# Latent attention: the query projection for two heads at a time, one token half per step

**Profile.** How to read it: one execution, slowest core, us unless ns; L and a number is a source line. 1 busy time by engine, 2 the same in 40 slices (tenths; PEclk the granted TensorE clock), 3 DMA queues, 4 the chain that set the end, 5 groups by cost and what they waited for, 6 DMA issues and landing times.

```text
span 1240.0 us, 18559 instructions
## 1 busy us (share of the span) xinstructions
PE 1226.5 (99%) x7013; PEld 1063.4 (86%) x7013; DVE 967.7 (78%) x1218; ACT 703.3 (57%) x1061; POOL 135.4 (11%) x249
## 2 busy tenths in 40 slices
PE   8999999999999999999999999999999999999998
PEld 7989888888778989998889888888888998888887
DVE  5867999977885798898788688997685898676654
ACT  6555555556465555555677566555564243755552
POOL 5000000010000211111133201120010010000000
PEclk9999999999999999999999999999999999999999
DMA  9746777665562798893132448997456587386540
GB/s 325 236 153 219 241 248 239 223 198 182 184 204 68 236 331 309 314 334 115 55 122 69 137 170 291 392 391 262 170 200 208 171 309 267 123 292 211 179 160 34
DMA packets 153649, 265.77 MB, mean 214 GB/s; under 512 B 6092, under 2 KB 110480, under 8 KB 153584
## 3 DMA queue, kind: packets, MB, share of 16 engines
q1 hardware_dynamic: 134560, 204.75, 48.8%
q0 software_dynamic: 18544, 59.65, 13.7%
q10 hardware_dynamic: 480, 0.49, 0.1%
HBM read 263.78 MB, written 1.08 MB: 214 GB/s over the span
## 4 chain that ended last, share of the span: by engine, by line
PE 87%; DVE 8%; ACT 2%; issue 2%; POOL 1%; DMA 0%; POOLq 0%; ACTq 0%; DVEq 0%
PE ps L1948 24%; PE ps L1928 17%; PE ps L1931 9%; PE ps L1914 4%; PE ps L1913 4%; PE ps L1912 4%; DVE w_lo L1141 2%; PE ps L1991 2%; PE ps L1992 2%; PE ps L1993 2%; PE ps L2055 2%; PE ps L1969 2%; PE ps L1971 2%; PE ps L1970 2%; PE ps L2057 2%
## 5 line engine op out<-in xcount | busy, mean ns | idle before, releaser
L1141 DVE TENSOR_TENSOR w_lo<-raw,w_hi 128x2048 fp32r<-128x2048 f32 (+3 forms) x211 | 434.1, 2071 | 32.2 <-ACT w_hi L580 31.9
L580 ACT ACTIVATE w_hi<-raw 128x2048 fp32r<-128x2048 f32 (+3 forms) x213 | 368.7, 1737 | 61.6 <-PE ps L1948 51.1
L1928 PE MATMUL ps<-xn,w_hi 128*128 128x512 f32 x976 | 244.9, 393 | 0.1
L1928 PEld LDWEIGHTS ps<-xn,w_hi 128*128 128x128 f32 x976 | 178.3, 189 | 35.3 <-issue 1.6
L1931 PEld LDWEIGHTS ps<-xn,w_lo 128*128 128x128 f32 x976 | 133.1, 190 | 9.6
L1931 PE MATMUL ps<-xn,w_lo 128*128 128x256 f32 x976 | 136.1, 283 | 0.0
L1948 PE MATMUL ps<-w_hi,a_hi 128*128 128x512 f32 x432 | 134.7, 393 | 0.2 <-DVE a_lo L1853 0.2
L661 ACT ACTIVATE work<-ps 128x512 f32<-128x512 f32 x61 | 36.3, 594 | 171.7 <-PE ps L1931 171.7
L1948 PE MATMUL ps<-w_lo,a_hi 128*128 128x512 f32 x432 | 133.6, 390 | 0.0
L1948 PE MATMUL ps<-w_hi,a_lo 128*128 128x512 f32 x432 | 133.3, 390 | 0.0
L1912 PE MATMUL ps<-xn,w_hi 128*128 128x256 f32 x432 | 122.8, 284 | 0.0
(11 more groups left out here) (362 smaller groups left out, 2007.7 us busy)
## 6 DMA issues: line engine op xcount, KB each, us to landing
raw<-in_ffn_w SPq DMA_DIRECT2D x64, 1024.0 KB, 5.6
side<-in_ada_w POOLq DMA_DIRECT2D x96, 512.0 KB, 6.1
raw<-in_ffn_w_in SPq DMA_DIRECT2D x40, 1024.0 KB, 5.2
raw<-in_ffn_w_out SPq DMA_DIRECT2D x32, 512.0 KB, 5.2
raw<-in_gm_w_in SPq DMA_DIRECT2D x16, 1024.0 KB, 6.5
raw<-in_od_w_in SPq DMA_DIRECT2D x12, 1024.0 KB, 5.4
raw<-in_gm_w_out SPq DMA_DIRECT2D x8, 1024.0 KB, 5.7
raw<-in_ev_w_in SPq DMA_DIRECT2D x7, 1024.0 KB, 12.4
```

The costliest lines, as they stand in the source:

```text
L580: nc.scalar.activation(w_hi[s][:, 0:w], raw[s][:, 0:w], ACT.Copy).then_inc(hi_done, 1)
L1141: nc.vector.tensor_tensor(w_lo[s][:, 0:w], raw[s][:, 0:w], w_hi[s][:, 0:w].bitcast(F32), ALU.subtract)\
L1928: nc.tensor.matmul(o, hi, xn[:, 512 * k:512 * k + 512], start=k == 0, stop=False)
```

**Old kernel.**

- time, median of 3 runs: 1242.0 us (1241.77 to 1242.34)
- span of the profiled execution: 1240.0 us
- TensorE matmul busy: 1226.5 us (99%)
- VectorE busy: 967.7 us (78%)
- ScalarE busy: 703.3 us (57%)
- granted TensorE clock: 1.000 over the whole span
- chain that ended last, by engine: PE 87%, DVE 8%, ACT 2%, issue 2%, POOL 1%
- query projection, 144 matmuls of 192 columns (lines 2367 to 2369): 285, 274 and 275 ns each in the mean
- 610 to 710 us, which holds the loop over heads: PE busy 98.55, DVE 81.05, ACT 69.46 us of 100

**Computes.**

```python
MLA_HEADS, QK_NOPE, QK_ROPE, V_DIM, Q_LORA, KV_LORA = 8, 128, 64, 128, 384, 256
QK_DIM = QK_NOPE + QK_ROPE          # 192

def mla_queries(h, wq_a, q_a_norm, wq_b, q_norm):
    B, S, _ = h.shape
    cq = rmsnorm_2(h @ wq_a, q_a_norm)                    # 256 x 384
    q = (cq @ wq_b).reshape(B, S, MLA_HEADS, QK_DIM)      # the projection that is changed
    return rmsnorm_2(q, q_norm)

def mla_keys_values(h, wkv_a, kv_a_norm, wkv_b, k_norm):
    B, S, _ = h.shape
    kv_a = h @ wkv_a
    ckv, k_pe = kv_a[..., :KV_LORA], kv_a[..., KV_LORA:]
    kv = (rmsnorm_2(ckv, kv_a_norm) @ wkv_b).reshape(B, S, MLA_HEADS, QK_NOPE + V_DIM)
    k_nope, v = kv[..., :QK_NOPE], kv[..., QK_NOPE:]
    k_pe = jnp.broadcast_to(k_pe[:, :, None, :], (B, S, MLA_HEADS, QK_ROPE))
    return rmsnorm_2(jnp.concatenate([k_nope, k_pe], axis=-1), k_norm), v

# then: rotary on the last 64 columns, softmax(q k^T * QK_DIM**-0.5) v for each head, and @ wo
```

**Patch.** The query projection now covers two heads (384 columns) and one token half in a call: `la_project_q(p, m)` is token half m of heads 2p and 2p+1. Pair 0 is projected whole before the loop, and steps 0 to 5 of the loop each project one half of a later pair; step 6 projects no queries. The query weights of a pair lie in the tile of one head: tiles 0, 1, 3 and 5 of the stage are 1664 columns wide (512 + 1152) and the others 512, where all were 1088. The work area for queries becomes two buffers of a pair each, the squares' sums go to another place, and the high and low parts of keys and queries lie in one slot instead of two. VectorE takes the low part of tile 1 in pieces of 512 and 1152 columns. Semaphore counts follow.

```diff
@@ -266,8 +266,10 @@
         kvb_v = kview(I["mla_wkv_b_2"][0])
         qb_v = kview(I["mla_wq_b_2"][0])
         for j in range(MH):
-            add([(lambda j: kvb_v[:, :, 256 * j:256 * j + 256], 2, 256, j),
-                 (lambda j: qb_v[:, :, QKD * j:QKD * j + QKD], 3, QKD, j)], 0, 0)
+            parts = [(lambda j: kvb_v[:, :, 256 * j:256 * j + 256], 2, 256, j)]
+            if j in (0, 1, 3, 5):
+                parts.append((lambda j: qb_v[:, :, QKD * j:QKD * j + 2 * QKD], 3, 2 * QKD, j + 1 if j else 0))
+            add(parts, 0, 0)
@@ -299,12 +301,33 @@
-        s_k, s_r = (T_HEAD + 3) % SLOTS, (T_HEAD + 2) % SLOTS
-        spare = width[T_HEAD]
+        s_k = (T_HEAD + 2) % SLOTS
+        spare = width[T_HEAD + 2]
         la_khi, la_klo = (w[s_k][:, spare:spare + 512] for w in (w_hi, w_lo))
-        la_khh, la_krl = (w[s_r][:, spare:spare + 512] for w in (w_hi, w_lo))
-        la_qhi, la_qlo = (w[s_k][:, spare + 512:spare + 768] for w in (w_hi, w_lo))
-        la_qst = w_hi[s_r][:, spare + 512:spare + 768]
+        la_khh, la_krl = (w[s_k][:, spare + 512:spare + 1024] for w in (w_hi, w_lo))
+        la_qhi, la_qlo = (w[s_k][:, spare + 1024:spare + 1280] for w in (w_hi, w_lo))
+        la_qst = w_hi[s_k][:, spare + 1280:spare + 1536]
+
+
+        la_qq = [wk(1280 * m, TT * 2 * QKD).rearrange("p (t h d) -> p t h d", t=TT, h=2) for m in range(2)]
+
+        def la_qn(i):
+
+            return la_qq[i // 2 % 2][:, :, i % 2, :]
+
+        def la_kv_done(i):
+
+            return (3 * (i + 1) // 2 if i % 2 else 3 * i // 2 + 2) if i else 1
+
+        def la_values_done(i):
+
+            return 2 * i + 2 if i else 1
+
+        def la_pair_done(p, m):
+
+            return 4 * p + 1 + 2 * m if p else 2 + m
+
+        la_qsq = zf[:, 4, :]
         la_red = wk(3072, 64)
         od_red = wk(6912, 128)
 
             def la_key_squares(i):
-                act.wait_ge(LA["head_kv"], i + 1)
+                if i == MH - 1:
+                    act.wait_ge(w_used, T_HEAD + MH)
+                else:
+                    act.wait_ge(LA["head_kv"], la_kv_done(i))
 
-            def la_queries(i):
-
-                act.wait_ge(w_used, T_HEAD + i + 1)
-                nc.scalar.activation(wk(0, TT * QKD), ps[2][:, 0:TT * QKD], ACT.Copy).then_inc(LA["values"], 1)
-                act.wait_ge(LA["values"], 2 * i + 2)
-                for t in range(TT):
-                    c = 76 + 2 * (i % 2) + t
-                    nc.scalar.activation(la_junk[:, KT * NOPE + QKD * t:KT * NOPE + QKD * t + QKD], la_qn[:, t, :], ACT.Square,
-                                         accum_out=st[:, c:c + 1]).then_inc(LA["a_sq"], 1)
+            def la_queries(p, m):
+
+
+                if m:
+                    act.wait_ge(w_used, T_HEAD + 2 * p + 1)
+                else:
+                    act.wait_ge(LA["head_kv"], 3 * p + 1 if p else 2)
+                q = la_qq[p % 2][:, m]
+                nc.scalar.activation(q, ps[2][:, 0:2 * QKD].rearrange("p (h d) -> p h d", h=2), ACT.Copy).then_inc(LA["values"], 1)
+                act.wait_ge(LA["values"], la_pair_done(p, m))
+                for n in range(2):
+                    c = 4 * (p % 2) + 2 * n + m
+                    nc.scalar.activation(la_junk[:, KT * NOPE + QKD * n:KT * NOPE + QKD * n + QKD], q[:, n, :], ACT.Square,
+                                         accum_out=la_qsq[:, c:c + 1]).then_inc(LA["a_sq"], 1)
@@ -958,7 +988,8 @@
             la_key_squares(0)
             la_values(0)
             split(T_LA + 6)
-            la_queries(0)
+            la_queries(0, 0)
+            la_queries(0, 1)
@@ -986,7 +1017,8 @@
                 if i + 1 < MH:
                     la_key_squares(i + 1)
                     la_values(i + 1)
-                    la_queries(i + 1)
+                if i + 2 < MH:
+                    la_queries(i // 2 + 1, i % 2)
...
+
+            def split_head1(m):
+
+                t = T_HEAD + 1
+                dve.wait_ge(hi_done, t + 1)
+                c = slice(512 * m, width[t] if m else 512)
+                nc.vector.tensor_tensor(w_lo[t % SLOTS][:, c], raw[t % SLOTS][:, c], w_hi[t % SLOTS][:, c].bitcast(F32), ALU.subtract)\
+                    .then_inc(lo_done if m else part_lo, 1)
...
             def la_rotary(i):
 
-                dve.wait_ge(LA["values"], 2 * i + 2)
-                x = la_qn[:, :, NOPE:]
+                dve.wait_ge(LA["values"], la_pair_done(i // 2, 1))
+                x = la_qn(i)[:, :, NOPE:]
...
             la_keys(0)
-            split(T_LA + 5)
+            split_head1(0)
             la_rotary(0)
             dve.wait_ge(ada_ps, 4)
             gate_rows(4, (4, 5), U_BC1 + 2)
-            split_half(T_HEAD + 2, 0)
+            split_head1(1)
             for i in range(MH):
                 if i == 1:
                     la_rest(1)
@@ -1704,7 +1743,7 @@
                 if i != 1:
                     la_rest(i)
                 if i == 0:
-                    split_half(T_HEAD + 2, 1)
+                    split(T_HEAD + 2)
                     la_keys(1)
                 elif i < MH - 1:
                     split(T_HEAD + i + 3)
@@ -2371,17 +2410,29 @@
 
             def la_project_kv(i, part=range(KT)):
 
-                pe.wait_ge(lo_done, T_HEAD + i + 1)
+                if i == 1:
+                    pe.wait_ge(part_lo, T_EV + 3)
+                else:
+                    pe.wait_ge(lo_done, T_HEAD + i + 1)
                 last = la_project(i, ckv, 2, part, 0, 256, lambda m: ps[m // 2][:, 256 * (m % 2):256 * (m % 2) + 256],
                                   None if i else 1)
                 if KT - 1 in part:
+                    last.then_inc(w_used if i == MH - 1 else LA["head_kv"], 1)
+
+            def la_project_q(p, m):
+
+
+                if p:
+                    pe.wait_ge(LA["kqlo"], 4 * p - 3 + 2 * m)
+                elif m:
+                    pe.wait_ge(LA["values"], la_pair_done(0, 0))
+                pe.wait_ge(lo_done, T_HEAD + (2 * p if p else 1))
+                last = la_project(2 * p - 1 if p else 0, cqt, 3, (m,), 512, 2 * QKD, lambda m: ps[2][:, 0:2 * QKD],
+                                  None if p or m else 3)
+                if m:
+                    last.then_inc(w_used, 2 if p else 1)
+                else:
                     last.then_inc(LA["head_kv"], 1)
-
-            def la_project_q(i):
-
-                if i:
-                    pe.wait_ge(LA["kqlo"], 2 * i - 1)
-                la_project(i, cqt, 3, range(TT), 512, QKD, lambda m: ps[2][:, QKD * m:QKD * m + QKD], None if i else 3).then_inc(w_used, 1)
 
             def la_transpose_keys(i):
                 pe.wait_ge(LA["kn"], i + 1)
@@ -2391,9 +2442,9 @@
 
             def la_transpose_queries(i):
                 pe.wait_ge(LA["qpe"], i + 1)
-                pe.wait_ge(LA["values"], 2 * i + 2)
+                pe.wait_ge(LA["values"], min(2 * i + 3, 2 * MH))
                 for t in range(TT):
-                    nc.tensor.transpose(ps[2][:, t * P:t * P + P], la_qn[:, t, 0:NOPE], ident)
+                    nc.tensor.transpose(ps[2][:, t * P:t * P + P], la_qn(i)[:, t, 0:NOPE], ident)
@@ -2450,7 +2501,8 @@
             last.then_inc(LA["lt_ps"], 1)
             pe.wait_ge(side_used, U_BC1 + 2)
             rows(3, (4, 5)).then_inc(ada_ps, 1)
-            la_project_q(0)
+            la_project_q(0, 0)
+            la_project_q(0, 1)
@@ -2460,7 +2512,8 @@
             for i in range(MH - 1):
                 if i:
                     la_project_kv(i + 1)
-                la_project_q(i + 1)
+                if i + 2 < MH:
+                    la_project_q(i // 2 + 1, i % 2)
                 if i:
                     la_weights(i - 1)
@@ -2727,13 +2780,14 @@
 
             for i in range(MH):
 
-                pool.wait_ge(LA["a_sq"], 6 * i + 4)
+                pool.wait_ge(LA["a_sq"], 6 * i + 6 if i else 4)
-                pool.wait_ge(LA["a_sq"], 6 * i + 6)
+                pool.wait_ge(LA["a_sq"], 12 * (i // 2) + 8)
                 p = 2 * (i % 2)
-                chain(nc.gpsimd.tensor_scalar(rs[:, 32:34], st[:, 76 + p:78 + p], 1.0, EPS * QKD, ALU.mult, ALU.add))
+                c = 4 * (i // 2 % 2) + p
+                chain(nc.gpsimd.tensor_scalar(rs[:, 32:34], la_qsq[:, c:c + 2], 1.0, EPS * QKD, ALU.mult, ALU.add))
                 nc.gpsimd.tensor_tensor(rstd[:, 32 + p:34 + p], rs[:, 32:34], half[:, 0:2], ALU.pow).then_inc(LA["a_rstd"], 1)
```

More of the change, by code:

```diff
@@ L924, in _ @@
             la_pt = wk(5120, 1024)
-            la_qn = wk(0, TT * QKD).rearrange("p (t d) -> p t d", t=TT)
             la_junk = acc[:, 1, :]
             def la_key_squares(i):
-                act.wait_ge(LA["head_kv"], i + 1)
+                if i == MH - 1:
+                    act.wait_ge(w_used, T_HEAD + MH)
+                else:
+                    act.wait_ge(LA["head_kv"], la_kv_done(i))
                 for t in range(KT):
@@ L1110, in build @@
         la_kn = wk(6144, KT * 256).rearrange("p (t d) -> p t d", t=KT)
```

(5 more changed lines are left out.)

**Estimate beforehand.** The prediction took TensorE to bound the stage with the loop over heads. Its terms, +2.1 us ahead of the loop, -2.5 in steps 1 to 5 and -0.6 in step 6, gave -1.0 us: 1241.0 us, 8 times in 10 between 1238.8 and 1243.3.

**After the run.** New time over old: 1.0017, so close to no change.

| | before | after |
|---|---|---|
| time, median of 21 runs each | 1241.77 us (1241.5 to 1242.62) | 1243.94 us (1243.6 to 1245.16) |
| ratio of after to before | | 1.0017, 95% interval 1.0011 to 1.0023 |
| span of the profiled execution | 1240.0 us | 1242.5 us |

A forecast was written before the change was run, and what follows sets the result against it.

The forecast's parts named there:

- Matmuls of 384 columns start 0.17 us apart, a step saves 0.5 us.: Query projection in the loop: nine matmuls of 384 columns take 1.55 us, against 2.09 us for 18 of 192.
- Steps 1 to 5 save 2.5 us.: Loop over heads, steps 1 to 5: each step saves 0.5 us on its query projection, 2.5 us in all.
- Step 6 gains 0.6 us more.: Step 6 loses its query projection; the gain ends after 0.6 us, where the probability transposes wait for la_rest.
- Ahead of the loop +2.1 us.: Before the loop: wider tile 0, pair 0 projected whole and the 1152-column piece together cost 2.1 us.
- The term of tile 0: Ahead of the loop: VectorE's low part grows from 1088 to 1664 columns, about 0.65 us more before head 0's latents.
- The other two terms: Ahead of the loop: pair 0's second half waiting for the first copy, about 1 us; 1152-column piece of tile 1, 0.5 us.
- The strongest way to the slower side: Loop and start: VectorE's cycle takes over, loop saves only 1 us, start costs 2.5 to 3; 1244.0 us, no separate chance.
- the slack written beside the forecast: Loop step: cycle from probabilities through scores and softmax to la_rest about 10.5 us, against TensorE's 10.65 us.
- TensorE bounds this stage: busy 98.55 of 100 us.: Loop over heads: saved matmul time counts nearly whole, if the exchange with VectorE keeps up.

**Why the prediction was wrong.**

The change made the kernel 2.2 us slower (1241.77 to 1243.94 us), where 1241.0 us was forecast. The main cause: the query pair of heads 0 and 1, projected whole ahead of the loop from a tile of 1664 columns, brings the first scores 2.5 us late; the wide low part of tile 3 adds 0.6 us in the loop's first step; and from there to its end the loop gives back only 1.0 us, because VectorE, and not TensorE, sets the steps with wide low parts. With tile 0 rounded and split for 1088 columns alone the changed kernel took 1242.83 us, with the second half of that pair not projected 1242.74, and with tile 3 narrowed 1243.41: 1.1, 1.2 and 0.5 us.

In the marks of the two traces, forecast against measured: ahead of the loop +2.1 and +2.46 us, step 1 -0.5 and +0.61, steps 2 to 5 -2.0 and -1.37, step 6 and the step behind it -0.6 and +0.41 (-0.21, then +0.62). The sums are -1.0 and +2.11 us.

- **"Matmuls of 384 columns start 0.17 us apart, a step saves 0.5 us."** The rate was right, the saving a little too large: nine took 1.67 us with the first one's delay, not 1.55, where 18 of 192 columns took 2.09. In two steps the whole stage moved by those 0.4 us, 11.10 to 10.68 us and 11.09 to 10.70.
- **"Steps 1 to 5 save 2.5 us."** This is the first of the two steps that failed. Half a microsecond was counted for every step from the distance of one TensorE group to the next, without asking which engine set the step. By the ends of la_rest the steps took 11.45, 11.12, 11.10, 11.09, 11.41 and 11.40 us before. The three of 11.1 shrank, to 11.00, 10.68 and 10.70; the first of them by 0.12 only, because it now holds a low part of 1664 columns (1.88 us on VectorE) and VectorE sets it. The others stayed at 11.43, 11.40 and 11.40. Of these the last two hold low parts of 2048 columns, 2.3 us each on VectorE. With these cut to 512 columns they fell to 10.68 and 10.54 us and the kernel to 1242.31 us. Those two steps of 11.4 were to be read from the trace before.
- **The loop's first step.** It was forecast to gain with the others. It lost instead: 0.3 us from la_rest to la_rest (8.90 to 9.19), 0.6 us from the first scores to the first probability transposes, because VectorE takes a low part of 1664 columns, not 1088, just ahead of la_rest and of the first probabilities. Its query projection saved nothing, since the transposes behind it wait for those probabilities (2.37 us from its start to theirs in both kernels). Cut back to 1088 columns the tile gave 0.53 us (1243.41).
- **"Step 6 gains 0.6 us more."** This is the other step that failed. The wait for la_rest was read rightly, but not the one behind it. When the kernel before ran without 17 of the 18 matmuls of that step's projection, the transposes started 0.54 us earlier and the weighted values did not: they wait for a copy that VectorE can only make after its 2.3 us low part and the rotary work. The time was 1241.69 us, against 1241.84. A gain up to the first wait is not a gain as long as a second one stands behind it.
- **"Ahead of the loop +2.1 us."** The mechanisms were right (the wider tile 0, the second half waiting for the copy of the first, the 1152-column piece), the sum was 0.4 us too small: 2.46 us at the first scores. The term of tile 0 was priced at 0.65 us, for VectorE's low part alone, and measured 1.1 us: the low part grew by 0.60 us (1.29 to 1.89), and ScalarE's rounding of the same tile, which stands in series before it, grew by 0.48 us (1.10 to 1.58), so VectorE waited 0.47 us for it. The other two terms, 1.5 us together, measured 1.38.
- **"The strongest way to the slower side": VectorE takes over in the steps with 1664-column low parts, the loop saves only 1 us, the start costs 2.5 to 3, 1244.0 us.** The time is hit almost exactly, and part of that is luck. The takeover is real in two steps (tile 3: 0.6 us lost; tile 5: 0.12 us gained instead of 0.4). But a full microsecond of the miss lies in step 6 and behind it, in the low parts of 2048 columns, which this alternative does not name. It should still have had the larger chance, for the slack written beside the forecast was 0.15 us (a cycle of 10.5 against 10.65 us), less than the 0.6 us by which each 1664-column low part is longer than one of 1088.
- **"TensorE bounds this stage: busy 98.55 of 100 us."** The premise behind both. In the Trainium skill, "Perfetto Trace Analysis", section "Identifying the Most-Contended Engine", matmul busy time is called a poor measure of how near a kernel is to its limit, since pipelined matmuls look smaller in the trace. This case's trace agrees with the warning, though here the records look larger: a matmul of 192 columns counts 0.27 us as busy while the next one starts 0.11 us after it, so short waits vanish from the busy share. 1.9 us of matmuls taken from that stage changed the time by 0.15 us, which is within the scatter.

What stays open: how the three costs ahead of the loop would shrink if the first pair were rounded in two pieces, keys first, or if heads 0 and 1 were projected singly, was not tried. The low part of tile 5 was not narrowed alone, and the equal 11.4 us between heads 1 and 2 is explained from the traces only. Of the 2.46 us at the first scores the two runs account for 1.1 and 1.2. That keys and rests now share one slot showed no wait of its own in the trace, but was not isolated.

**What to carry to other kernels.**

In a pipelined loop over several engines, measure each step by an event that occurs once per step (here the end of la_rest), and a second one on another engine, and sort the steps by length before pricing a change: those set by another engine give nothing back, and a change can move a step from one engine to the other. When work is batched for two units, the first batch stands whole ahead of the loop, with all its preparation in series on every engine that touches it, and that is paid in full while the saving may not be. Ask of a removed piece of work what the engine waits for next, and next after that.

**What was not expected of the hardware.**

- Four parts relieved singly added up almost exactly, 4.47 us against 4.39 us together, although they lie on three engines and 90 us apart. The stage behaves as one chain of dependences.
- Leaving 1.9 us of matmuls out of a stage whose TensorE busy share is 98.55% changed the time by 0.15 us.
- Cutting two low parts of 2.3 us to 0.7 us (1.6 us each) took 0.7 and 0.9 us off the two steps (11.40 to 10.68 and 10.54), though VectorE was busy only 11.02 us of the 13 us from 687 to 700: an engine can set a step without being busy all the time, as the rest of its cycle is a wait for ScalarE's exponentials (1.36 us in each step before the reciprocals), which themselves wait for VectorE's maxima.
